# Feed-forward operand formed on VectorE by pairs of tiles from products with both norm weights

**Profile.** One profiled execution on the slowest core, in us unless ns is written; L12 is line 12 of the kernel. 1 busy time (PEld: TensorE's weight loads), 2 busy tenths in 40 slices (PEclk: granted clock), 3 DMA queues, 4 the chain that ended last, 5 costly groups with the idle time before them and its releaser, 6 DMA issues.

```text
span 635.7 us, 10715 instructions; the slowest of 8 cores (632.1 to 635.7 us)
## 1 busy us (share of the span) xinstructions
PE 611.5 (96%) x4424; PEld 576.6 (91%) x4424; DVE 281.8 (44%) x748; ACT 134.2 (21%) x303; POOL 25.0 (4%) x54
## 2 busy tenths in 40 slices
PE   4999999999999999999999999999999999999994
PEld 4789999999988887889987799999999899999994
DVE  1554364549848889825564331111112523222003
ACT  2202221113335532110147320000011400001000
POOL 3100000000000000000000000000002200000001
PEclk9999999999999999999999998999999999999998
DMA  8968589428895000065695464788988688987821
GB/s 230 272 212 275 192 212 296 151 69 267 263 105 142 1 0 2 1 205 176 191 327 162 133 201 160 236 268 268 314 265 276 201 272 258 290 269 267 275 74 37
DMA packets 39184, 124.19 MB, mean 195 GB/s; under 512 B 9272, under 2 KB 9912, under 8 KB 38624
## 3 DMA queue, kind: packets, MB, share of 16 engines
q1 hardware_dynamic: 39136, 123.51, 64.4%
HBM read 121.21 MB, written 2.28 MB: 194 GB/s over the span
## 4 chain that ended last, share of the span: by engine, by line
PE 88%; DVE 4%; DMA 3%; ACT 2%; issue 1%; POOL 1%; SPq 1%; DVEq 0%; ACTq 0%
PE PS L498 43%; PE PS L907 7%; PE PS L632 6%; PE PS L646 6%; PE PS L521 5%; PE PS L512 4%; DMA x_in<-in_x_chunks 3%; PE PS L680 3%; PE PS L583 2%; PE PS L615 2%; PE PS L692 2%; PE PS L663 2%; DVE sq_sum L1273 1%; PE PS L818 1%; PE PS L842 1%
## 5 line engine op out<-in xcount | busy, mean ns | idle before, releaser
L498 PE MATMUL PS<-A_own,w_raw 128*128 128x144 f32 (+1 forms) x1152 | 157.8, 294 | 0.0
L498 PEld LDWEIGHTS PS<-A_own,w_raw 128*128 128x128 f32 x1152 | 151.4, 191 | 2.1 <-issue 1.9
L498 PE MATMUL PS<-f_op,w_raw 128*128 128x144 f32 x704 | 88.0, 287 | 0.0
L498 PEld LDWEIGHTS PS<-f_op,w_raw 128*128 128x128 f32 x704 | 86.7, 190 | 1.1 <-ACT f_op L1177 0.9
L1468 DVE SCALAR_TENSOR_TENSOR c_out<-ext,taps,c_out 128x174 f32<-128x174 f32 x240 | 76.8, 394 | 0.0
L1668 DVE SCALAR_TENSOR_TENSOR ga<-g_th,PS 128x144 f32<-128x144 f32 x24 | 7.3, 304 | 83.6 <-PE PS L498 83.6
L907 PE MATMUL PS<-G_op,w_raw 128*128 128x144 f32 x352 | 43.3, 286 | 0.0
L907 PEld LDWEIGHTS PS<-G_op,w_raw 128*128 128x128 f32 x352 | 43.2, 190 | 0.0
L512 PE MATMUL PS<-A_mem,w_raw 128*128 128x256 f32 x128 | 31.1, 399 | 2.9 <-ACT A_mem L931 2.9
L512 PEld LDWEIGHTS PS<-A_mem,w_raw 128*128 128x128 f32 x128 | 24.9, 199 | 6.6 <-issue 3.1
L521 PE MATMUL PS<-w_raw,A_mem 128*128 128x128 f32 x256 | 29.7, 276 | 0.0
(11 more groups left out here) (256 smaller groups left out, 807.7 us busy)
## 6 DMA issues: line engine op xcount, KB each, us to landing
w_raw<-in_weights SPq DMA_DIRECT2D x202, 512.0 KB, 5.1
x_in<-in_x_chunks SPq DMA_DIRECT2D x10, 512.0 KB, 6.8
w_raw<-in_x_rows SPq DMA_DIRECT2D x8, 512.0 KB, 5.4
C_S<-in_state_c SPq DMA_DIRECT2D x1, 1028.0 KB, 9.7
out_state_s<-C_S SPq DMA_DIRECT2D x1, 1028.0 KB, 7.6
cache_kT<-in_cache_k SPq DMA_DIRECT2D x1, 1024.0 KB, 12.5
cache_v<-in_cache_v SPq DMA_DIRECT2D x1, 1024.0 KB, 11.6
w_raw<-in_state_keys SPq DMA_DIRECT2D x2, 512.0 KB, 4.8
```

The costliest lines, as they stand in the source:

```text
L498: last = nc.tensor.matmul(out_tile(out_no(u), width), raw(u)[:, k], moving(k), start=k == 0, stop=k == KT - 1)
```

**Old kernel.**

- timed runs: 638.55, 663.17, 663.25 us, median 663.17
- the profiled execution's own time: 637.52 us
- span of its slowest core: 635.7 us (632.1 to 635.7)
- TensorE products busy: 611.5 us, 96%
- VectorE / ScalarE / GpSimd busy: 281.8 / 134.2 / 25.0 us
- share of the chain that ended last: TensorE 88%, VectorE 4%, DMA 3%, ScalarE 2%, GpSimd 1%
- first feed-forward product: 704 TensorE instructions, 88.0 us
- f_op tiles, ScalarE, 128x144: 8, 414 ns each
- the three stores of the result: 2.0 us from issue to landing

**Task.**

```python
def rms_norm(x, g):
    y = x * lax.rsqrt(jnp.mean(x * x, axis=-1, keepdims=True) + RMS_EPS)
    return y * g

x = x + rms_norm(mixed @ w_out, g_mix_post)
fa, fb = jnp.split(rms_norm(x, g_ffn_pre) @ w_ffn_in, 2, axis=-1)
x = x + rms_norm((jax.nn.silu(fa) * fb) @ w_ffn_out, g_ffn_post)
```

**Change tried.** While the output projection runs, ScalarE forms x_res times the feed-forward norm weight into f_op, and VectorE evicts each tile of the projection twice: times the post-norm weight (y_o), and times the product of both weights (y_g). Once the norm's factor is there, VectorE multiplies y_g by it and adds it to f_op, by pairs of tiles (128x288), and the same with y_o and x_res, interleaved. The squares of x_res are added by pairs on VectorE, and TensorE sums the last two tiles with two products after the third feed-forward unit instead of one after the second. The final scaling and addition run on VectorE alone, in groups of 3, 3 and 2 tiles.

```diff
...
 NU = FO0 + FT
 ADDED = 7
-LAST = (slice(0, 2), slice(2, 5), slice(5, KT))
+LAST = (slice(0, 3), slice(3, 6), slice(6, KT))
 NTAP = CW * KT
 VH = DH // 2
 V1 = VH + 1
...
         mk_T = sb("mk_T", [P, KT, MEM])
         mv = sb("mv", [P, 2, D])
         q_T, k_T = sb("q_T", [P, KT, NOWN]), sb("k_T", [P, KT, NOWN])
-        y_ml, y_xa = k_T, v_T
+        post_ffn = sb("post_ffn", [P, KT])
+        y_ml, y_xa, y_g = k_T, v_T, q_T
...
             for c in range(2 * FT):
                 own_unit(FI0 + c, f_op, f_done if c == 0 else None)
-                if c == 1:
-                    pe.wait_ge(rm_total, 1)
+                if c == 2:
+                    pe.wait_ge(rm_total, 3)
                     pe.wait_ge(rm_root, 1)
-                    nc.tensor.matmul(PS[:, 4, 0:NOWN], ones[:], l_total[:], start=True, stop=True).then_inc(rm_sum, 1)
+                    for i in range(2):
+                        last = nc.tensor.matmul(PS[:, 4, 0:NOWN], ones[:], l_sq[:, i], start=i == 0, stop=i == 1)
+                    last.then_inc(rm_sum, 1)
             for u in range(FO0, NU):
                 wait_loaded(pe, u)
...
                 nc.scalar.activation(root_eps[:, i:i + 1], eps[:, 0:1], ACT.Sqrt)
             root_table(0)
+            act.wait_ge(x_res_loaded, 16)
             for c in range(KT):
+                nc.scalar.activation(f_op[:, c], x_res[:, c], ACT.Copy, scale=cols[:, V_FFN, c:c + 1]).then_inc(x_gained, 1)
                 out_square(OUT0 + c, c)
             norm_root(0)
-            for k in range(KT):
-                act.wait_ge(rm_add, k + 1)
-                nc.scalar.activation(f_op[:, k], x_res[:, k], ACT.Copy, scale=cols[:, V_FFN, k:k + 1]).then_inc(f_done, 1)
             for b in range(4):
-                act.wait_ge(rm_add, 2 * b + 2)
+                if b == 0:
+                    act.wait_ge(rm_sum, 1)
+                act.wait_ge(rm_add, b + 1)
                 nc.scalar.activation(l_sq[:, 2 * b:2 * b + 2], x_res[:, 2 * b:2 * b + 2], ACT.Square).then_inc(rm_sq, 1)
             norm_root(1)
             act.wait_ge(w_used, FI0)
...
             added = [0]
             add_squares(1)
-            for k in range(KT):
-                pool.wait_ge(y_scl, k + 1)
-                if k == 0:
-                    pool.wait_ge(x_res_loaded, 16)
-                nc.gpsimd.tensor_tensor(x_res[:, k], x_res[:, k], y_o[:, k], ALU.add).then_inc(rm_add, 1)
             add_squares(KT + 1)
-
-            pool.wait_ge(y_rms, 1)
-            ks = LAST[2]
-            nc.gpsimd.tensor_tensor(y_o[:, ks], y_o[:, ks], rms[:, 0].unsqueeze(1).broadcast_to([P, ks.stop - ks.start, NOWN]), ALU.mult).then_inc(y_kept, 1)
-            pool.wait_ge(y_kept, 1)
-            nc.gpsimd.tensor_tensor(y_o[:, ks], y_o[:, ks], x_res[:, ks], ALU.add).then_inc(y_done[2], 1)
         @block.vector
...
             def keep_out(u, c, gain, i):
                 dve.wait_ge(out_sq, KT * i + c + 1)
-                nc.vector.tensor_scalar(y_o[:, c], out_tile(out_no(u, c), NOWN), cols[:, gain, c:c + 1], None, ALU.mult).then_inc(own_dve, 1)
+                last = nc.vector.tensor_scalar(y_o[:, c], out_tile(out_no(u, c), NOWN), cols[:, gain, c:c + 1], None, ALU.mult)
+                if i == 0:
+                    last = nc.vector.tensor_scalar(y_g[:, c], out_tile(out_no(u, c), NOWN), post_ffn[:, c:c + 1], None, ALU.mult)
+                last.then_inc(own_dve, 1)
+            steps.link(nc.vector.tensor_tensor(post_ffn[:], cols[:, V_POST], cols[:, V_FFN], ALU.mult))
             for c in range(KT):
                 keep_out(OUT0 + c, c, V_POST, 0)
...
             norm_inverse(0)
             dve.wait_ge(own_dve, evicted(out_no(OUT0 + KT - 1), "D"))
-            for k in range(KT):
-                nc.vector.tensor_tensor(y_o[:, k], y_o[:, k], rms[:, 0], ALU.mult).then_inc(y_scl, 1)
-            dve.wait_ge(rm_sq, 4)
-            nc.vector.tensor_reduce(l_total[:], l_sq[:].rearrange("p k c -> p c k"), AX_X, ALU.add).then_inc(rm_total, 1)
+
+            def by_root(n):
+                return rms[:, 0].unsqueeze(1).broadcast_to([P, n, NOWN])
+
+            def token_scale(b):
+                ks = slice(2 * b, 2 * b + 2)
+                nc.vector.tensor_tensor(y_g[:, ks], y_g[:, ks], by_root(2), ALU.mult).then_inc(f_scl, 1)
+
+            def token_add(b):
+                ks = slice(2 * b, 2 * b + 2)
+                dve.wait_ge(f_scl, b + 1)
+                nc.vector.tensor_tensor(f_op[:, ks], f_op[:, ks], y_g[:, ks], ALU.add).then_inc(f_done, 2)
+
+            def keep_scale(b):
+                ks = slice(2 * b, 2 * b + 2)
+                nc.vector.tensor_tensor(y_o[:, ks], y_o[:, ks], by_root(2), ALU.mult).then_inc(y_scl, 1)
+
+            def keep_add(b):
+                ks = slice(2 * b, 2 * b + 2)
+                dve.wait_ge(y_scl, b + 1)
+                nc.vector.tensor_tensor(x_res[:, ks], x_res[:, ks], y_o[:, ks], ALU.add).then_inc(rm_add, 1)
+
+            def square_add(b):
+                dve.wait_ge(rm_sq, b + 1)
+                if b > 1:
+                    dve.wait_ge(rm_total, b - 1)
+                if b:
+                    nc.vector.tensor_tensor(l_sq[:, 0:2], l_sq[:, 0:2], l_sq[:, 2 * b:2 * b + 2], ALU.add).then_inc(rm_total, 1)
+
+            dve.wait_ge(x_gained, KT)
+            token_scale(0)
+            for b in range(1, 4):
+                token_scale(b)
+                token_add(b - 1)
+            keep_scale(0)
+            token_add(3)
+            keep_scale(1)
+            keep_add(0)
+            keep_scale(2)
+            keep_add(1)
+            keep_scale(3)
+            keep_add(2)
+            keep_add(3)
+            for b in range(1, 4):
+                square_add(b)
             norm_inverse(1)
...
                 keep_out(FO0 + (FT * (c + 1) - 1) // KT, c, V_FPOST, 1)
             norm_inverse(2)
             dve.wait_ge(own_dve, evicted(out_no(NU - 1, KT - 1), "D"))
-            dve.sem_inc(y_rms, 1)
-            for b in range(2):
+
+            def last_scale(b):
                 ks = LAST[b]
-                steps.link(nc.vector.tensor_tensor(y_o[:, ks], y_o[:, ks], rms[:, 0].unsqueeze(1).broadcast_to([P, ks.stop - ks.start, NOWN]), ALU.mult))
+                nc.vector.tensor_tensor(y_o[:, ks], y_o[:, ks], by_root(ks.stop - ks.start), ALU.mult).then_inc(y_kept, 1)
+
+            def last_add(b):
+                ks = LAST[b]
+                dve.wait_ge(y_kept, b + 1)
                 nc.vector.tensor_tensor(y_o[:, ks], y_o[:, ks], x_res[:, ks], ALU.add).then_inc(y_done[b], 1)
+            last_scale(0)
+            last_scale(1)
+            last_add(0)
+            last_scale(2)
+            last_add(1)
+            last_add(2)
 OUTS = {"y": (P, KT, NOWN), "state_p": (P, 2, V1), "state_s": (P, H, 2, E1), "m": (H, 2), "conv_p": (P, KT, CB), "conv_s": (P, KT, CB),
```

More of the change, by code:

```diff
@@ L353, in trunk @@
         mix_done, x_res_loaded, out_sq = sem("mix_done"), sem("x_res_loaded"), sem("out_sq")
-        rm_sq, rm_sum, rm_root, rm_add, rm_added, rm_total, y_scl = (
-            sem(n) for n in ("rm_sq", "rm_sum", "rm_root", "rm_add", "rm_added", "rm_total", "y_scl"))
-        f_done, f_tanh, g_done, fo_done, y_kept, y_rms = (sem(n) for n in ("f_done", "f_tanh", "g_done", "fo_done", "y_kept", "y_rms"))
+        rm_sq, rm_sum, rm_root, rm_add, rm_added, rm_total, y_scl, x_gained, f_scl = (
+            sem(n) for n in ("rm_sq", "rm_sum", "rm_root", "rm_add", "rm_added", "rm_total", "y_scl", "x_gained", "f_scl"))
+        f_done, f_tanh, g_done, fo_done, y_kept = (sem(n) for n in ("f_done", "f_tanh", "g_done", "fo_done", "y_kept"))
         y_done = [sem(f"y_done{b}") for b in range(3)]
```

**Effect.** New time over old: 0.9931, so faster.

The kernel after takes 0.9931 of the time before, interval 0.9914 to 0.9947: 0.7% faster, some 4.4 us of 638. The profiled executions took 637.52 us before and 634.18 us after. In both kernels some timed runs, of 656 us and more, show cores of one die or of both at a lower granted clock; the ratio leaves them out, though the plain median of the seven runs after, 659.14 us, does not.

A forecast was written before the change was run, and what follows sets the result against it. The prediction took TensorE to bound the kernel, with 88% of the chain that ended last. Gains of 1.4 us in the middle and 0.8 at the end, together 2.2, took 638.55 to 636 us, range 634 to 662.

The forecast's parts named there:

- The stall for the sum: Between the projections: TensorE's 1.20 us wait for the square total goes, less 0.25 for the second summing product.
- The forming of f_op: Between the projections: VectorE alone, by pairs, completes f_op at about 496.1 instead of 496.84, worth 0.45 us.
- the price of a pair operation: Between the projections: one VectorE operation on 288 columns estimated at 0.46 us, from 0.31 for 144 and 0.61 for 432.
- The end: Final scaling and addition: six VectorE operations alone take 3.4 us, the last store then issues by itself; gain 0.8 us.
- the store's term: At the very end: the last store issues by itself instead of behind another, 0.4 us of the gain there.
- Contention: At the end: VectorE's product of 288 columns took 1.40 us beside GpSimd; alone 288 columns were priced at 0.46.
- The strongest way to slower: Between the projections: pairs cost 0.70 us, f_op lands at 498.3, the sum stalls TensorE past 503, giving 640 us; slower 0.02.

**Why the prediction was right in direction and too small in size.**

The forecast was 636 us, a gain of 2.2 us (0.35%), in a range of 634 to 662. The kernel gained 0.7%, some 4.4 us, which is at the lower end of that range. Of this 3.8 us can be placed: 1.94 us between the projections, where 1.4 were forecast, and 1.87 us at the end, where 0.8 were. Both places were named, and both terms were too small.

**Main cause of the outcome.** TensorE and the last store wait less. Between the projections, TensorE stalled 1.20 us for the second sum of squares and was starved while f_op came in tile by tile; both nearly vanish, and the two depend on each other. Asking for the sum one unit later, and nothing else, took the stage between the first and the last reciprocal from 136.75 to 135.76 us. The whole change with the sum asked for early again took 136.16, and the whole change as it is takes 134.81. Forming f_op on VectorE with the sum left as it was, in place and in form, makes the stage longer, 138.69. At the end, with only the final scaling moved to VectorE alone, the stage from the last reciprocal to the end of the span went from 8.39 to 6.51 us, all that the whole change gains there (6.52). With GpSimd made busy with useless products beside it, it went to 9.28.

**The stall for the sum: right.** The prediction had the 1.20 us stall vanish, since TensorE would ask one unit later, about when the squares are added up, less 0.25 for a second summing product. From the end of the last f_op product ahead of the sum to the first one behind it TensorE took 1.34 us before (499.36 to 500.70) and 0.33 after (500.29 to 500.62): 1.01 us against 0.95 forecast. What was not forecast is that 0.22 us come back at the fifth unit, which waits in every run that asks after the third.

**The forming of f_op: mis-sized, 0.45 us forecast, 1.2 measured.** The step that failed is the price of a pair operation, put at 0.46 us apiece. One does last 0.45, but the next starts after 0.37, so the ninth ends at 495.56, and not at 496.1 (or 496.3 from the later start of this profile). The first two units on f_op took 5.50 us before and 4.31 with the new forming. The price of one operation standing alone was used for a chain of them in which no operation needs the result just ahead of it. That is the whole of the miss: f_op was complete 1.45 us earlier than before (4.49 us after the first reciprocal's start instead of 5.94), and less 0.25 for the second tile still to be multiplied this is the 1.2 measured. The new forming differs from the old in three things, pairs, products formed ahead, and no GpSimd beside VectorE; no run separates them. The Trainium skill, "VectorE: DVE Perf Modes", section on the TRN2 errata, gives (N + 151) / 0.96 ns for an fp32 operation on two tensors. By this formula of the Trainium skill 288 columns take an estimated 457 ns and 432 columns 607; the rows here agree as to the length of one, 0.45 and 0.60 us, but the distance from start to start in the chains is 0.37 and 0.52.

**The end: mis-sized, 0.8 us forecast, 1.87 measured.** The prediction gave 0.4 us to VectorE's operations and 0.4 to the last store no longer queueing behind another. On the slowest cores the operations took 3.84 us before and 2.90 after, 0.9 instead of 0.4, again because they start 0.37 and 0.52 us apart. The product now also starts 0.04 us after the reciprocal where it waited 0.17 for a signal. From the last operation to the end of the span it was 2.99 us and is 2.54 on those cores, 0.45 less and close to the forecast. But the slowest core before had the shortest such stretch of the eight: the median of the eight cores went from 3.3 to 2.5 us, 0.8 instead of 0.4. So the store's term was too small as well. Before, two stores went out behind the last operation and now one does; that the last one is smaller is not the cause, for with the scaling on VectorE alone and the last store as large as before the stage was as short, 6.51 us. Why the other store cost most cores more than the forecast's 0.4 us stays open.

**Contention: right.** That VectorE's product of 288 columns took 1.40 us beside GpSimd stood in the prediction, which priced VectorE alone at 0.46 us for 288 columns and 0.61 for 432; alone they take 0.45 and 0.60. The run with useless work on GpSimd shows GpSimd as the cause: VectorE's sum of 432 columns went from 0.60 to 1.49 us. The Trainium skill, "GPSIMD Engine Reference", section Specifications, says that GpSimd shares its SBUF interfaces with VectorE and that they contend with VectorE instructions that have two SBUF inputs; this run agrees, and the reciprocal, which has one input, kept its 1.05 us beside GpSimd.

**The strongest way to slower** was pair operations of 0.70 us, which would have landed f_op late. They lasted 0.45 with GpSimd idle, and none was slowed.

**What to carry to other kernels.**

A price read from an operation that stands alone overstates a chain of independent ones on the same engine: read the distance from start to start. Where one engine feeds TensorE twice in a row, here the operand and then a sum, a faster first step may only lengthen the wait at the second; move the point where the second is asked for as well. Before sharing elementwise work between VectorE and GpSimd, compare VectorE's time for one operation beside GpSimd with its time alone: here 1.40 against 0.45 us for 288 columns, so sharing lost.

**What the runs showed of the hardware that was not expected.**

A stall can be paid for twice. When f_op was formed on VectorE but the sum of squares kept its long reduction and its early place, TensorE stood idle for 2.46 us, and the granted clock then went from 1.00 to 0.50, that is from 2.4 to 1.2 GHz, for more than three microseconds, on the slowest core from between 503 and 504 us on. Behind the second reciprocal that stage ran 128.0 us (138.69 - 10.69) against 126.33 (136.75 - 10.42) before, so the clock cost about 1.7 us beyond the wait itself; over all eight cores it was 1.5 to 1.7 us (138.53 to 138.70 against 137.02, the sum of 10.69 and 126.33). An idle time of 1.36 us at the same point, in the kernel after with the sum asked for early, left no such mark: the granted clock stayed at 1.00 on every core, and the stage behind the second reciprocal took 126.33 us (136.16 - 9.83). That the idle time brought the clock down is read from this one run and its eight cores; it was not varied on its own. The Trainium skill, "TensorE: Matmul & The Clock Gate", Part 1, describes this gate by the engine's recent activity and names the two levels; the rows agree.

A VectorE operation on two SBUF tensors takes 2.5 to 3 times as long beside GpSimd (1.49 against 0.60, 1.34 against 0.45 us), though a product that started 0.2 us ahead of GpSimd's operation kept its 0.61 us. So for the final scaling and addition the two engines together took 3.84 us where VectorE alone takes 2.90.
